# Window attention with the turned probabilities as the stationary operand, and no turning of its result

## The edit

`attend` swaps the operands: the stationary one is pTs[:, a, i, :] (128 keys by 128 queries), and vcur[:, t, :] with its 64 columns moves. The result comes out with the tokens on the partitions, 64 columns for each block and a, which is the order that gated_attention wants. The loop over a is now the outer one. oT with its copy, its transposes and its two semaphores goes, and DVE reads bank 7 behind att_done. The room of oT in SBUF is left empty, so that all later tiles keep their addresses. Line numbers behind the removed ones change by up to 16: L748 becomes L740, L754 becomes L746, L1650 becomes L1634.

```diff
--- before.py
+++ after.py
@@ -156,7 +156,7 @@
     ss = sb("ss", [P, NT, P])
     SF = sb("SF", [P, NCH, P]); SB = sb("SB", [P, NCH, P])
     vv = sb("vv", [P, NT, P])
-    oT = sb("oT", [P, T])
+    at[0] += 4 * T
     tht = sb("tht", [P, NT, 3, P])
     G1 = sb("G1", [P, NT, P])
     gainq = sb("gainq", [P, P])
@@ -352,7 +352,6 @@
     aq_ready, kcur_ready, vcur_ready = sem("aq_ready"), sem("kcur_ready"), sem("vcur_ready")
     s_done, s_ready, mx_ready, nm_ready, p_ready = sem("s_done"), sem("s_ready"), sem("mx_ready"), sem("nm_ready"), sem("p_ready")
     pT_done, pT_ready, att_done = sem("pT_done"), sem("pT_ready"), sem("att_done")
-    oT_ready, oT_done = sem("oT_ready"), sem("oT_done")
     se_ready, l_step, att_step, ma_ready = sem("se_ready"), sem("l_step"), sem("att_step"), sem("ma_ready")
 
     mT_done, mh_done, ml_done = sem("mT_done"), sem("mh_done"), sem("ml_done")
@@ -722,19 +721,12 @@
                     pe.wait_ge(vcur_ready, h + 1)
                     if not first(h):
                         pe.wait_ge(st_ready, 16 * h)
-                for i, t in enumerate(tiles):
-                    for a in range(2):
-                        last = nc.tensor.matmul(bank[7][a * DH:(a + 1) * DH, n * P:(n + 1) * P], vcur[:, t, :],
-                                                pTs[:, a, i, :], start=i == 0, stop=i == len(tiles) - 1)
+                for a in range(2):
+                    cols = slice(n * P + a * DH, n * P + (a + 1) * DH)
+                    for i, t in enumerate(tiles):
+                        last = nc.tensor.matmul(bank[7][:, cols], pTs[:, a, i, :], vcur[:, t, :],
+                                                start=i == 0, stop=i == len(tiles) - 1)
                 last.then_inc(att_done, 1)
-
-            def turn_attention(h):
-
-                pe.wait_ge(oT_ready, h + 1)
-                pe.wait_ge(s_ready, 8 * h + 8)
-                for j in range(NT):
-                    last = nc.tensor.transpose(bank[4][:, j * P:(j + 1) * P], oT[:, j * P:(j + 1) * P], ident)
-                last.then_inc(oT_done, 1)
 
             def keys_and_chunk_scores(h, d):
 
@@ -784,7 +776,6 @@
                 attend(h, (6, 7))
                 keys_and_chunk_scores(h, 0)
                 project_tokens(7, 3, 4, pb + 8, ts_free, 4 * h + 2)
-                turn_attention(h)
                 keys_and_chunk_scores(h, 1)
 
             at_head(head, pe)
@@ -1195,12 +1186,6 @@
                 if d == 0 and not first(h):
                     act.wait_ge(U_done, 2 * h)
                 A((ktF, ktB)[d][:, :, :], bank[2].rearrange("p (j s) -> p j s", j=NT), ACT.Copy).then_inc(kt_ready, 1)
-
-            def evac_oT(h):
-                act.wait_ge(att_done, 4 * h + 4)
-                if not first(h):
-                    act.wait_ge(oT_done, h)
-                A(oT[:, :], bank[7], ACT.Copy).then_inc(oT_ready, 1)
 
             def head(h, is_first, is_last):
                 pg = 8 * h + PRE_G
@@ -1258,7 +1243,6 @@
                 act.wait_ge(l_step, 3 * h + 1)
                 A(att[:, 32:40], att[:, 24:32], ACT.Exp).then_inc(se_ready, 1)
                 token_gates(h, 2)
-                evac_oT(h)
                 evac_kT(h, 0)
                 token_gates(h, 3)
                 evac_kT(h, 1)
@@ -1646,9 +1630,9 @@
 
             def gated_attention(h):
                 dve.wait_ge(l_step, 3 * h + 3)
-                dve.wait_ge(oT_done, h + 1)
+                dve.wait_ge(att_done, 4 * h + 4)
                 V.tensor_tensor(attn1[:, :, :].rearrange("p j (a d) -> p (j a) d", a=2),
-                                bank[4].rearrange("p (g d) -> p g d", d=DH),
+                                bank[7].rearrange("p (g d) -> p g d", d=DH),
                                 att[:, 48:56].unsqueeze(2).to_broadcast([P, 8, DH]), ALU.mult).then_inc(att_step, 1)
                 dve.wait_ge(att_step, 2 * h + 1)
                 dve.wait_ge(tht_ready, 4 * h + 4)
```

## What the kernel has to compute

```python
def window_attention(q_pre, k_pre, v_pre, sink):
    # blocks of 128 queries; each sees the block before, its own and the one behind (span of 384 keys)
    s = jnp.einsum('bnqkgd,bnskd->bnkgqs', q, kb).astype(jnp.float32) * (AT_HEAD_DIM ** -0.5)
    ...
    p = jnp.exp(s - m)
    p = p / (jnp.sum(p, axis=-1, keepdims=True) + jnp.exp(sink_l - m))
    o = jnp.einsum('bnkgqs,bnskd->bnqkgd', p.astype(vb.dtype), vb)
    return o.reshape(bsz, seqlen, AT_QWIDTH)
```

## The kernel as it stood

| | us |
|---|---|
| median of 3 runs | 1791.99 |
| lowest, highest | 1791.13, 1792.11 |
| the profiled execution's time | 1793.42 |
| its span | 1791.7 |
| PE busy in it | 1755.1 (98%) |

### Its profile

The page is one execution under the profiler, slowest core; times in us unless marked ns, Lnnn a source line. Parts: engine busy times, 40 slices in busy tenths (PEclk is TensorE's granted clock), DMA queues, the critical chain, the costliest instruction groups (busy, mean ns, idle before and its releaser), DMA issues.

```text
span 1791.7 us, 26515 instructions
## 1 busy us (share of the span) xinstructions
PE 1755.1 (98%) x8973; PEld 1287.6 (72%) x8973; DVE 1422.3 (79%) x1450; ACT 1143.2 (64%) x1122; POOL 311.7 (17%) x241
## 2 busy tenths in 40 slices
PE   6999999999999989999999999999999999999997
PEld 5777777777778867777777777777777777777765
DVE  4565666576558688988898898889888988898898
ACT  4534644464455467777777777777777777777783
POOL 0012102201210011111211121112111211211153
PEclk9999999999999999999999999999999999999999
DMA  7422332233117489999999999999999999999985
GB/s 207 130 84 58 105 94 67 73 105 98 42 60 257 149 270 355 394 376 374 370 362 375 376 364 365 379 366 367 366 380 364 371 369 374 373 366 366 380 338 235
DMA packets 159058, 488.44 MB, mean 273 GB/s; under 512 B 13186, under 2 KB 83122, under 8 KB 125520
## 3 DMA queue, kind: packets, MB, share of 16 engines
q1 hardware_dynamic: 151936, 471.48, 72.0%
q0 software_dynamic: 7088, 16.52, 2.7%
HBM read 479.43 MB, written 24.39 MB: 281 GB/s over the span
## 4 chain that ended last, share of the span: by engine, by line
PE 96%; DVE 2%; issue 1%; ACT 0%; DMA 0%; SPq 0%; DVEq 0%; ACTq 0%
PE psum L327 28%; PE psum L329 27%; PE psum L328 27%; PE psum L970 1%; PE psum L697 1%; PE psum L727 1%; PE psum L713 1%; PE psum L1006 1%; PE psum L954 1%; PE psum L680 1%; PE psum L664 1%; PE psum L674 1%; DVE wL L1703 1%; PE psum L754 1%; PE psum L748 0%
## 5 line engine op out<-in xcount | busy, mean ns | idle before, releaser
L1703 DVE TENSOR_TENSOR wL<-wraw,wH 128x2048 fp32r<-128x2048 f32 x388 | 882.5, 2288 | 125.5 <-ACT wH L425 121.3
L425 ACT ACTIVATE wH<-wraw 128x2048 fp32r<-128x2048 f32 x388 | 744.1, 1919 | 296.4 <-PE psum L329 287.3
L327 PE MATMUL psum<-wH,xTH 128*96 128x512 f32 x1040 | 417.6, 402 | 3.6 <-DVE wL L1703 3.5
L329 PE MATMUL psum<-wH,xTL 128*96 128x512 f32 x1040 | 409.4, 394 | 0.0
L328 PE MATMUL psum<-wL,xTH 128*96 128x512 f32 x1040 | 409.3, 394 | 0.0
L327 PEld LDWEIGHTS psum<-wH,xTH 128*96 128x96 f32 x1040 | 168.5, 162 | 75.9 <-DVE wL L1703 4.5
L329 PEld LDWEIGHTS psum<-wH,xTL 128*96 128x96 f32 x1040 | 168.4, 162 | 72.8
L328 PEld LDWEIGHTS psum<-wL,xTH 128*96 128x96 f32 x1040 | 168.6, 162 | 69.6
L327 PE MATMUL psum<-wH,aTH 128*96 128x512 f32 x496 | 196.4, 396 | 0.0
L329 PE MATMUL psum<-wH,aTL 128*96 128x512 f32 x496 | 194.9, 393 | 0.0
L328 PE MATMUL psum<-wL,aTH 128*96 128x512 f32 x496 | 194.4, 392 | 0.0
(11 more groups left out here) (272 smaller groups left out, 2167.4 us busy)
## 6 DMA issues: line engine op xcount, KB each, us to landing
wraw<-in_w_up_gate SPq DMA_DIRECT2D x256, 1024.0 KB, 7.0
wraw<-in_w_down SPq DMA_DIRECT2D x128, 1024.0 KB, 7.5
fraw<-in_w_in SPq DMA_DIRECT2D x68, 512.0 KB, 4.0
yd<-in_consts SPq DMA_DIRECT2D x8, 1024.0 KB, 7.8
wraw<-yd SPq DMA_DIRECT2D x3, 2048.0 KB, 11.2
wraw<-in_w_out SPq DMA_DIRECT2D x4, 1024.0 KB, 4.8
xt<-in_x SPq DMA_DIRECT2D x4, 512.0 KB, 6.3
hres<-in_x SPq DMA_DIRECT2D x4, 512.0 KB, 5.4
```

What stands on the lines that cost most here:

```text
L327: nc.tensor.matmul(ps, lh, rh, start=start, stop=False)
L329: return nc.tensor.matmul(ps, ll, rh, start=False, stop=stop)
L425: nc.scalar.activation(wH[:, b % SPLIT, :], raw(b), ACT.Copy).then_inc(p_hi, 1)
L1703: V.tensor_tensor(wL[:, b % SPLIT, :], raw(b), wH[:, b % SPLIT, :].bitcast(F32), ALU.subtract).then_inc(p_lo, 1)
```

## Forecast, written ahead of the run

The prediction took PE (TensorE), busy throughout the front part, as the bound. The new product's +7.4 us and the removed turning's -3.1 gave +4.3 on 1791.99, a median of 1796.3 us, range 1794.4 to 1798.3.

## Measured

The edit hardly moved the run time (+0.32%).

The changed kernel takes 1797.8 us (median of 7, 1797.34 to 1800.24) against 1792.11 of the kernel before (median of 7, 1791.13 to 1792.72). The ratio is 1.0032 with a 95% interval of 1.0022 to 1.0042: slower by 5.7 us, 3.9 to 7.5. The forecast was +4.3 us, 1796.3, with a range up to 1798.3.

A forecast was written before the change was run, and what follows sets the result against it.

The forecast's parts named there:

- The bound: Front part, one pass per head: PE busy 480.00 of 480.00 us, so only PE's microseconds there move the span.
- The old product: Attend before: two half-width products run in the time of one, with about 0.30 us of break at each attend.
- The new product: Attend after: 0.111 us per record, 0.055 for a group's first; +7.4 us over 32 groups.
- the exit: Step from each new product group into the turning behind it: 0.02 us extra, between 0 and 0.04.
- The turning: Four transposes of attend's result per head go, 0.44 us each head, seven of eight on the path: -3.1 us.
- The sum: Whole kernel: 7.4 - 3.1 = +4.3 us, median 1796.3 us.
- an expert part whose length moves by over a microsecond: Sign of a wrong forecast, in the experts behind the front part: their length changes by over a microsecond.
- Faster by streaming columns: Rival for attend's product: moving columns set the pace, 0.06 us a record; 10.8 us less, 1781.2; 6 in 100.
- Breaks that stay: Rival at each attend: the 0.30 us breaks remain with full width; 9.6 us more, 1805.9; 6 in 100.
- Nothing gained from the turning: Rival at the removed transposes: some other wait takes their place; +7.4 us, 1799.4; 2 in 100.
- Within 0.2%: Rival, same mechanism in the front part: zero exit steps and a saving in all eight heads; 3.3 us, 1795.3; 2 in 10.

The follow-up runs named there:

- the delays: Kernel before with the last probability turning of each head repeated 2, 5 or 10 more times: medians 0.9, 5.1 and 9.4 us longer.
- turn_only: Changed kernel with the product back in its old form, so only the result's turning and copy are gone; output wrong: median 2.9 us below the kernel before.
- halves: Changed kernel with each product cut into two of 64 stationary columns, in both halves of the array's columns: median 1.1 us below the kernel before (-2.9 to 0.4).
- product_only: Kernel before with the new product alone; copy to oT and its transposes kept as dead work: median 8.2 us above the kernel before (5.4 to 10.2).
- narrow: Changed kernel with only 32 of 64 value columns moving; output wrong: 2025.88 us, whole time not comparable; front part 4.24 us longer than in the kernel before.

## Review

### Why the prediction was right

**The bound.** The front is PE's alone: an edit of PE's work there moves the end by its own length, as the delays show (1.6, 4.4 and 8.6 us of it gave 0.9, 5.1 and 9.4, each with the interval of the table), and eight copies less on ACT gave nothing visible: in turn_only, which drops them too, the front moved by the turnings alone.

**The old product.** The pairing (two half-width products in the time of one) and the break of about 0.30 us were read from steps and not seen directly. Both were borne out: the breaks vanished with the full-width form and came back with halves, and halves needs both halves side by side to take 0.85 us for 24 records.

**The new product.** The step of 0.111 us came from two neighbours with 32 and 96 moving columns, and it is 0.111 with 64. That the load is what costs it was read partly from load records of 192 ns against 137; the turnings' 138 ns at full width show that this reading alone would not carry it, and the steps do. Group lengths to the first turning were put at 1.53 and 1.08 and are 1.51 and 1.06; the exit lies in the step behind instead. The term was +7.4 and is +7.3 by product_only. Narrow adds that below 64 moving columns nothing is left to gain.

**The turning.** -3.1 for seven of eight, and turn_only has -3.09, with the eighth in PE's wait on L1633 (L1634 in the changed kernel).

**The sum.** +4.3 forecast, +4.27 in the front, +5.7 and +4.0 in the two measurements. That sum and front agree within 0.03 us is in part luck, since the prediction left 0.6 us open in the product's term alone. The first median lies 1.5 above the forecast and inside the range. Its surplus is not explained by any step of the change, and one of the signs that the prediction named for being wrong was there: an expert part whose length moves by over a microsecond. It moved by 2.8 us in the first profile of the changed kernel and by 0.3 in the second, so the sign tells more of the execution than of the edit. The spread that the range allowed for this was about right; the "0.5 us between runs" that I wrote was too little, since the kernel before alone ran from 1789.78 to 1795.44 in the last comparison.

**The rivals.** Faster by streaming columns: the step of 0.111 excludes it, where this rival needs 0.06, and in narrow half the columns change nothing. The figure that the prediction sets beside this rival, about 60 cycles for 1 to 64 columns (the Trainium skill, TensorE: Matmul & The Clock Gate, section Back-to-back issue gap), would be 0.025 us at 2.4 GHz, an estimate from the page; it is not the rival's 0.06, and this product shows neither. Breaks that stay: excluded by the entry of 0.23. Nothing gained from the turning: excluded by the -3.09 of turn_only. Within 0.2%: its mechanism, 3.3 us in all, is excluded by the front of 4.27 and by turn_only, which has seven turnings and not eight. The medians alone exclude less: the ratios are 1.0032 and 1.0024, and the interval of the second begins at 1.0014.

**The rule of the page on array tiling.** The Trainium skill, TensorEngine Tiling (Array Packing), section Performance Considerations, advises two column tiles with swapped operands for 64 moving columns. That is the form of the kernel before, and the trace agrees: to the first turning it takes 1.13 us a group of three key tiles, the full-width form 1.51. Halves, which keeps the new operands and uses two column tiles, takes 1.17.

### What to carry to other kernels

Before swapping a matmul's operands, count for each record both what moves and what must be loaded, and look for a row with the same stationary width and type: here a float32 record with 128 columns to load cost 0.111 us with 32, 64 or 96 columns moving, so fewer moving columns bought nothing. If the swapped layout is wanted, cut the stationary side in halves of the array's columns, so that the loads pair up; and put pieces of the same tile shape next to each other, since each change of shape that went saved about 0.15 us. Count these changes in both orders first: with a projection on either side, two pieces of different shape have as many one way round as the other. A piece of work that is saved just ahead of a wait on another engine is not saved, as the 0.44 us of the last head show.

### What the runs showed that I had not expected

What half the moving columns save inside a group (1.25 us for 1.28) is given back in the step behind it: narrow's turnings take 0.39 us where the changed kernel's take 0.37. And single executions of one program can differ by microseconds in a single stretch while another repeats: the front took 484.39 and 484.40 us in two profiles of the kernel before, and 488.66 in both of the changed one, but from the last gather to the second expert's activation the changed kernel took 81.58 and 79.06 us, so one profile can carry a difference of 2.5 us that isn't the edit's.
